# Sample projections in column groups, and a later or earlier place for casts, norms and closings

**Trace summary.** One profiled execution on the slowest core, in us unless ns is written; L12 is line 12 of the kernel. 1 busy time (PEld: TensorE's weight loads), 2 busy tenths in 40 slices (PEclk: granted clock), 3 DMA queues, 4 the chain that ended last, 5 costly groups with the idle time before them and its releaser, 6 DMA issues.

```text
span 1956.1 us, 34043 instructions; the slowest of 8 cores (1948.2 to 1956.1 us)
## 1 busy us (share of the span) xinstructions
PE 1911.5 (98%) x10164; PEld 939.9 (48%) x10164; DVE 1094.9 (56%) x2067; ACT 834.9 (43%) x1705; POOL 445.5 (23%) x877
## 2 busy tenths in 40 slices
PE   5999999999999999999999999999999999999998
PEld 2444454444444444444787444444444444444443
DVE  6765665755754761773485277257437716733542
ACT  3653544544544541561454065145325505522431
POOL 3343433433431210220121032012102202200100
PEclk9999999999999999999999999999999999999999
DMA  8875676786899971783475178258527716733521
GB/s 156 182 157 135 95 165 137 132 178 139 133 159 284 297 220 54 223 251 102 135 245 161 67 228 238 96 158 246 146 91 248 231 55 199 232 119 112 156 78 67
DMA packets 148454, 318.28 MB, mean 163 GB/s; under 512 B 72664, under 2 KB 74528, under 8 KB 148272
## 3 DMA queue, kind: packets, MB, share of 16 engines
q1 hardware_dynamic: 138896, 282.54, 49.2%
q0 software_dynamic: 9376, 33.56, 12.0%
HBM read 281.64 MB, written 77.34 MB: 184 GB/s over the span
## 4 chain that ended last, share of the span: by engine, by line
PE 93%; DMA 2%; DVE 2%; issue 1%; ACT 1%; POOL 1%; DVEq 0%; POOLq 0%; ACTq 0%; SPq 0%
PE RR L646 14%; PE GA L646 13%; PE GB L646 12%; PE GB L668 11%; PE RR L668 6%; PE GA L668 6%; PE GB L588 4%; PE GA L588 4%; PE GA L593 4%; PE GB L593 3%; PE GA L607 2%; PE GB L607 2%; PE GB L643 1%; PE PX L643 1%; PE GA L643 1%; PE RR L643 1%
## 5 line engine op out<-in xcount | busy, mean ns | idle before, releaser
L1016 DVE SCALAR_TENSOR_TENSOR yc<-tmp,cvec,yc 128x512 f32<-128x512 f32 x256 | 192.3, 751 | 249.5 <-ACT yc L1277 245.8
L646 PE MATMUL RR<-hT,slab 128*128 128x512 bf16 x1232 | 278.5, 379 | 1.5 <-ACT po L1087 1.5
L646 PE MATMUL GA<-hT,slab 128*128 128x512 bf16 x1232 | 278.5, 379 | 0.1
L646 PE MATMUL GB<-hT,slab 128*128 128x512 bf16 x1120 | 253.1, 379 | 0.0
L1434 POOL COPY tmp<-halo_f 128x2 f32<-128x2 f32 x256 | 123.4, 482 | 463.8 <-DVE yc L1020 463.8
L646 PEld LDWEIGHTS RR<-hT,slab 128*128 128x128 bf16 x1232 | 120.5, 98 | 147.1 <-issue 2.0
L1020 DVE SCALAR_TENSOR_TENSOR yc<-tmp,cvec,yc 128x512 f32<-128x512 f32 x256 | 190.2, 743 | 0.8
L646 PEld LDWEIGHTS GA<-hT,slab 128*128 128x128 bf16 x1232 | 120.3, 98 | 145.9 <-issue 1.3
L961 DVE TENSOR_SCALAR st_y<-st_y 128x1 f32<-128x1 f32 (+1 forms) x32 | 4.9, 153 | 325.7 <-ACT junk L1257 325.7
L646 PEld LDWEIGHTS GB<-hT,slab 128*128 128x128 bf16 x1120 | 109.6, 98 | 132.1
L1247 ACT ACTIVATE qrot<-yc 128x512 bf16<-128x512 f32 x256 | 162.0, 633 | 17.6 <-DVE yc L1020 17.5
(11 more groups left out here) (390 smaller groups left out, 3207.8 us busy)
## 6 DMA issues: line engine op xcount, KB each, us to landing
slab<-wug_d SPq DMA_DIRECT2D x256, 512.0 KB, 5.0
f_d<-po SPq DMA_DIRECT2D x32, 512.0 KB, 4.8
wug_d<-w_ug POOLq DMA_DIRECT2D x32, 512.0 KB, 6.4
xr<-xp SPq DMA_DIRECT2D x32, 512.0 KB, 7.7
x_d<-xr SPq DMA_DIRECT2D x32, 512.0 KB, 7.3
xr<-x_d SPq DMA_DIRECT2D x32, 512.0 KB, 5.0
yp<-xr SPq DMA_DIRECT2D x31, 512.0 KB, 2.8
xa<-xp SPq DMA_DIRECT2D x30, 512.0 KB, 5.1
```

The costliest lines, as they stand in the source:

```text
L646: x = e.matmul(pair[:, u * 512:(u + 1) * 512], lhsT=wugv[:, q % NWUG, u, k, :], rhs=hT[:, t % 2, k, 0:512], start=(k == 0), stop=(k == 7))
L1016: e.scalar_tensor_tensor(out=a, in0=up[:, 1:513], scalar=fwc(c, 1), in1=a, op0=ALU.mult, op1=ALU.add).then_inc(s_a1, 1)
```

**Old kernel.**

| | us or share |
|---|---|
| median of 3 executions | 1959.23 |
| lowest to highest | 1958.2 to 2205.5 |
| the profiled execution's own time | 1957.62 |
| span of its slowest core (core 1) | 1956.1 |
| spans of all cores | 1948.2 to 1956.1 |
| TensorE (PE) busy | 1911.5, 98% |
| VectorE (DVE) busy | 1094.9, 56% |
| ScalarE (ACT) busy | 834.9, 43% |
| GpSimd (POOL) busy | 445.5, 23% |
| TensorE on the chain that ended last | 93% |
| mean granted clock of TensorE | 0.999 to 1.000 |

**Reference program.**

```python
h = rms_norm(x, pre_mix_w)
p = h @ w_in                      # 1024 -> 3584 columns: q, k, v, g (512 each), and B, C, hc
q = rotary(q, pos); k = rotary(k, pos) * RET_DK ** -0.5
o, s_new = retention_chunkwise(q, k, v, s_ret)         # 4 heads of 128, chunks of 64 frames
o = rms_norm(o, ret_norm_w) * silu(g)
yc = B * causal_dwconv(C * hc, conv_w)
x = x + rms_norm(concatenate([o, yc]) @ w_out, post_mix_w)
h2 = rms_norm(x, pre_ffn_w)
u = causal_dwconv(h2 @ w_up, ffn_conv_w)
x = x + rms_norm((gelu(u) * (h2 @ w_gate)) @ w_down, post_ffn_w)
```

**Modification.** Four things are changed together.

The sample's k, v, q and g are no longer four projections at four units, each in partitions 0 to 15 of a bank. They are done at unit 3 of tile 2, in one burst of 32 matmuls that takes turns over four groups of 32 columns of the array (`tile_position=(0, 32 * g)`), so that their results stand in partitions 0, 32, 64 and 96. The consumers follow: ScalarE copies q, v and g out, VectorE rotates k at unit 5 and q at unit 9, GpSimd joins them at units 6 and 10.

The product with w_out of the sample takes turns over two groups of columns, one for each half of the output; two copies instead of one bring it out.

The casts of w_up and w_gate go from units 12, 15, 18, 21, 24 to units 3, 7, 11, 14, 17, and that of w_down from unit 27 to unit 20.

The squares, norms, scalings and transposes of the next tile's rows and some steps of tile 0's closing come one to three units later.

```diff
-NSQ = by_tile((16, 17, 29, 31), (1, 3, 9, 11))
-NRM = by_tile((17, 19, 30, 32), (3, 4, 9, 12))
-NPW = by_tile((18, 20, 31, 33), (4, 6, 11, 14))
-NSC = by_tile((19, 23, 31, 33), (5, 7, 11, 15))
-NTR = by_tile((21, 25, 31, 33), (9, 11, 16, 19))
-UGC = (12, 15, 18, 21, 24)
+NSQ = by_tile((16, 17, 29, 31), (2, 3, 11, 13))
+NRM = by_tile((17, 19, 30, 32), (4, 5, 11, 13))
+NPW = by_tile((18, 20, 31, 33), (5, 7, 13, 15))
+NSC = by_tile((19, 23, 31, 33), (6, 8, 13, 15))
+NTR = by_tile((21, 25, 31, 33), (9, 11, 17, 19))
+UGC = (3, 7, 11, 14, 17)
+DNC = 20
-CLOSE1 = {"ld": 0, "sq": 3, "rm": 4, "pw": 4, "nm": 5, "ad": 7, "fs": 8, "fr": 9, "fp": 9, "fc": 11, "xs": 9, "hs": 13}
+CLOSE1 = {"ld": 0, "sq": 3, "rm": 4, "pw": 4, "nm": 7, "ad": 10, "fs": 11, "fr": 12, "fp": 12, "fc": 13, "xs": 12, "hs": 15}
...
             def sample(t, n):
-                if t == ST and n in (1, 3, 6, 9):
-                    kind = {1: "k", 3: "v", 6: "q", 9: "g"}[n]
...
-                    out = R0 if n in (1, 6) else R1
+                if t == ST and n == 3:
+                    e.wait_ge(d_hn[PRE_S % 2], turn_count(PRE_S))
+                    e.wait_ge(s_ev, fin_unit(t - 1, 2) + 1)
+                    e.wait_ge(s_retb, 4 * t)
                     for k in range(8):
-                        x = e.matmul(out[:DEC, :], lhsT=hT_s[:, k, :], rhs=slab[:, SLAB[kind], k, :], start=(k == 0), stop=(k == 7))
-                    x.then_inc(s_spe, 1)
+                        for g, kind in enumerate(("k", "v", "q", "g")):
+                            x = e.matmul((R0, R1)[g % 2][32 * g:32 * g + DEC, :], lhsT=hT_s[:, k, :], rhs=slab[:, SLAB[kind], k, :], start=(k == 0), stop=(k == 7), tile_position=(0, 32 * g))
+                            if k == 7:
+                                x.then_inc(s_spe, 1)
...
-                    for half in range(2):
-                        for k in range(8):
-                            x = e.matmul(RR[:DEC, half * 512:(half + 1) * 512], lhsT=(qT_s[:, k, :] if k < 4 else mix_s[:, k - 4, :]), rhs=slab[:, 7 + half, k, :],
-                                         start=(k == 0), stop=(k == 7))
-                    x.then_inc(s_spe, 1)
+                    for k in range(8):
+                        for half in range(2):
+                            x = e.matmul(RR[32 * half:32 * half + DEC, half * 512:(half + 1) * 512], lhsT=(qT_s[:, k, :] if k < 4 else mix_s[:, k - 4, :]), rhs=slab[:, 7 + half, k, :],
+                                         start=(k == 0), stop=(k == 7), tile_position=(0, 32 * half))
+                            if k == 7:
+                                x.then_inc(s_spe, 1)
...
-                if 1 <= t <= 6 and n == 27:
+                if 1 <= t <= 6 and n == DNC:
                     cast_down(t - 1)
```

More of the change, by code:

```diff
@@ L248, in build_program @@
     hc_g = po[:DEC, 1, 0:512]
+    q_s, g_s = xr[:DEC, 1, 0:512], xr[:DEC, 1, 512:1024]
     st_rs = small[:DEC, 8:20]
@@ L391, in build_program @@
         SD = count("rk rq gs pm S ah rb z c1 c2 c3 c4 c5 mix " + " ".join("h%d p%d a%d q%d r%d b%d o%d m%d" % ((g,) * 8) for g in range(4)) + " dn")
-        SA = count("v th tr rs hc rt g0 g1 g2 g3 fT fc")
+        SA = count("q th tr rs hc rt g0 g1 g2 g3 fT fc")
         SO = count("rk kte rq rp")
-        SE = count("k v q g tr sc kv o E rt f dn0 dn1 dn2 dn3 co")
+        SE = count("k v q g tr sc kv o E rt f0 f dn0 dn1 dn2 dn3 co")
         def freed(t, n):
@@ L761, in sample @@
             def sample(t, n):
[L762 to L765, removed]
+                if t == ST and n in (5, 9):
+                    e.wait_ge(s_sact, SA["q"])
+                    e.wait_ge(*stored(ST - 1, 2)) if n == 5 else e.wait_ge(s_spl, SO["rk"])
+                    rotate(R0[:DEC, :] if n == 5 else q_s, DEC, rot_s[:DEC, 0], rs_1, rs_2, s_sdv)
                 if t == ST and n == 11:
@@ L769, in sample @@
                     e.wait_ge(s_sact, SA["th"])
-                    e.scalar_tensor_tensor(out=gs_s, in0=hc_g, scalar=1.0, in1=R1[:DEC, :], op0=ALU.add, op1=ALU.mult).then_inc(s_sdv, 1)
+                    e.scalar_tensor_tensor(out=gs_s, in0=hc_g, scalar=1.0, in1=g_s, op0=ALU.add, op1=ALU.mult).then_inc(s_sdv, 1)
                 if t == ST + 1 and n == 2:
@@ L1115, in sample @@
                 if t == ST and n == 4:
-                    e.wait_ge(s_spe, SE["v"])
-                    e.activation(out=v_s, in_=R1[:DEC, :], func=AF.Copy).then_inc(s_sact, 1)
-                if t == ST and n == 10:
                     e.wait_ge(s_spe, SE["g"])
+                    e.activation(out=q_s, in_=R0[64:64 + DEC, :], func=AF.Copy).then_inc(s_sact, 1)
+                    e.activation(out=v_s, in_=R1[32:32 + DEC, :], func=AF.Copy)
+                if t == ST and n == 6:
+                    e.activation(out=g_s, in_=R1[96:96 + DEC, :], func=AF.Copy)
                     e.wait_ge(*stored(ST - 1, 3))
-                    e.activation(out=hc_g, in_=R1[:DEC, :], func=AF.Tanh, scale=0.5).then_inc(s_sact, 1)
+                    e.activation(out=hc_g, in_=R1[96:96 + DEC, :], func=AF.Tanh, scale=0.5).then_inc(s_sact, 1)
                 if t == ST and n == 13:
@@ L1140, in sample @@
                     e.wait_ge(s_spe, SE["f"])
-                    put_out(t, 4, DEC, RR)
+                    u = out_unit(t, 4)
+                    e.wait_ge(d_f[u % 2], 16 * (u // 2))
+                    for half in range(2):
+                        x = e.activation(out=po[:DEC, u % 2, half * 512:(half + 1) * 512], in_=RR[32 * half:32 * half + DEC, half * 512:(half + 1) * 512], func=AF.Copy)
+                    x.then_inc(s_ev, 1)
             def extras(t, n):
@@ L1359, in sample @@
             def sample(t, n):
-                if t == ST and n == 3:
+                if t == ST and n == 6:
                     e.wait_ge(s_sdv, SD["rk"])
@@ L1364, in sample @@
                     e.tensor_tensor(out=heads(kte_s), in0=heads(rs_k), in1=te_t[:DEC, 0, :].unsqueeze(2).broadcast_to([DEC, H, 128]), op=ALU.mult).then_inc(s_spl, 1)
-                if t == ST and n == 8:
+                if t == ST and n == 10:
                     e.wait_ge(s_sdv, SD["rq"])
```

**Outcome.** Run time went up by 1.7%.

The kernel became slower: 1992.95 us (median of four executions, 1987.89 to 1999.16) against 1960.1 us for the kernel before, beside it on the same chip. The ratio is 1.0173, 95% interval 1.0153 to 1.0193. The prediction was 1950.6 us, in a range of 1945.5 to 1956. (One execution of before in which a die's clock was disturbed, 2205.5 us, is left out of the ratio.)

A forecast was written before the change was run, and what follows sets the result against it. The prediction took TensorE to bound the kernel in the mixing stage: 1959.2 - 7.1 (column groups) - 2 (waits) + 0.5 (tighter q chain) = 1950.6 us, with a range of 1945.5 to 1956.

The forecast's parts named there:

- the squares come one unit later. I count 2 us of gain there: Late mixing stage: w_down's cast at unit 20 ends before the output stores, squares come one unit later; 2 us gained.
- The forecast's other side: Mixing stage: casts from unit 3 on meet next rows' loads; a 2.6 us wait in each of six tiles, 15.6 us, 1968 us.
- The gain from putting the sample's projections into column groups: Sample's projections in mixing stage: burst of 32 matmuls gains 5.4 us, w_out in two groups 1.7 us; together 7.1 us.
- The cost of the tighter chain behind q: Mixing stage, from q's rotation at unit 9 to the transposes at unit 12: 0.5 us lost.
- The wait that moving the casts was to remove: Late mixing stage: TensorE waited 3.3 us for ScalarE's copy of kT, 2.6 us of it once, behind the next row's squares.

**Why the prediction was wrong.**

**The forecast was 1950.6 us and the kernel took 1993 us.** The step that failed was "the squares come one unit later. I count 2 us of gain there": the later norms of the next tile's rows were taken as slack given to a waiting ScalarE. They were a cost, and the largest term of all: with them and the closings of tile 0's rows back at their old places the same kernel took 1947.7 us.

**The main cause: the later norm steps took away what held a cast back, and delayed the row loads into it.** The steps of each engine are placed by the 36 units of a tile's program. GpSimd's power of the third row's statistic moved from unit 11 to 13. At unit 11 it would have stood ahead of the cast moved there and made it wait for the row's squares. Without it, two casts go out close together (1.14 us for both to be issued in tile 3, 5.3 us apart in tile 2), just around the load of the fourth row, which then takes 9 to 13 us instead of about 5. VectorE, in order, waits for that row's squares (4.43 us in tile 3) ahead of the product of the retention scores with their mask; TensorE waits for that product, 29.7 us over six tiles, and runs at a lower clock after each wait, which cost about 12 us more (an estimate: 32.3 us of loss in the stage, less 27.8 us of added waits, plus 7.2 us of saved matmuls). Put back alone, that one number brought the ratio to the kernel before from 1.0173 to 1.0051; with the casts alone put back it was 1.0052. With all norm and closing steps put back and the casts still early the kernel took 1947.7 us, ratio 0.9963 (0.9948 to 0.9977).

**What remains of the norms' cost.** With the casts at their old units and the norms late, the ratio is still 1.0052. The first two rows are scaled a unit later, so the last two loads go out later, while VectorE meets the last row's statistic at nearly the same point of its program (unit 13 instead of 12). The later load also goes out just behind the cast of unit 12 in five of six tiles and takes 5.7 to 8.1 us, where the kernel before took 3.7 to 4.9. Waits of at most 2.0 us stay, 11.0 us in total against 3.8, and the clock falls behind two of the six. Four waits of 0.7 us for VectorE's `ret_b`, 2.8 us in total, are there with the late norms and closings and gone without them. With the early casts kept and the first two rows' steps put back alone, the ratio was 1.0109 (1.0051 to 1.0167), with executions at 1966 and at 1987 us.

**The forecast's other side, that casts from unit 3 on meet the loads of the next rows and make TensorE wait, named the place but not the condition.** Its price was 2.6 us a tile, 1968 us in all; the waits were 3.3 to 6.7 us and came with a clock loss that it left out. And with the early casts alone in the kernel before, no cost was seen: 1952.98 us, ratio 1.0002 (0.9978 to 1.0025). A collision of this size needed the late norms.

**The gain from putting the sample's projections into column groups was foreseen rightly, in its size on TensorE.** The burst of 32 matmuls takes 1.84 us to the next work, where four pieces had taken 7.3; the product with w_out takes 1.83 us where it took 3.55. That is 7.2 us against a forecast of 7.1. The Trainium skill, "TensorE: Matmul & The Clock Gate", section "Part 3: Packing small matmuls — row/col tiling", says that small matmuls placed on different tiles run concurrently in the same array; this trace agrees, with 32 in 1.84 us, 58 ns each.

**The cost of the tighter chain behind q was undersized.** The shorter distance from q's rotation to the sample's transposes at unit 12 was put at 0.5 us of loss. The transposes wait 1.8 to 2.0 us for GpSimd's joined q, so 7.2 - 1.9 = 5.3 us are left. With the column groups alone the medians of that kernel and the one before differ by 4.1 us, which their interval (0.9960 to 1.0022) does not tell from nothing, and between the kernel with groups and early casts and the one with early casts alone by 5.3 us (1947.68 and 1952.98).

**The wait that moving the casts was to remove is gone; its worth in time is not resolved.** The forecast took w_down's cast away from the end-of-tile stores so that TensorE's wait for ScalarE's kT, 3.3 us on the core it read, would shrink. On the eight cores of the kernel before this wait was 0.8 to 3.7 us; in the changed kernel it is at most 0.2 us, with the early casts alone at most 0.5, and with the casts alone put back 0.9 to 3.7. The early casts alone brought medians 2.6 us apart, which their interval does not tell from nothing.

**Left open.** The later steps of the closings of tile 0's rows were never moved by themselves. The waits for the mask product stand in tiles 1 and 2 too (6.7 and 4.5 us), where no closing runs, so the closings are not needed for these waits; whether they add to the cost later is not shown.

**What to carry to other kernels.**

A step that waits, in the program of an engine that also issues DMAs, is a gate for the DMAs behind it. Before moving such a step later, look at what stands behind it, and where each freed transfer will meet a load that something needs soon. "Later" gives slack only to the engine that had to wait; if the step frees a buffer, the load behind it becomes late by as much, and the engine that waits for it may be at the same place in its program as before. Move one group of steps at a time: here late norms and closings cost about 14 us by themselves and early casts nothing, and the two together cost about 38 us over the kernel with the column groups alone.

**What the runs showed of the hardware.**

The clock can fall after a short wait, and not only the length of the wait decides. In the kernel with the casts put back, a wait of 1.93 us of a TensorE that had been at clock 1.00 was followed by a mean granted clock of 0.57 over 3 us, while a wait of 2.03 us in the same execution (at 365 us) left it at 1.00. A wait of 2.10 us in the kernel with one power put back, one of 2.6 us in the kernel before and its wait of 0.41 us at 141.8 us (window 138 to 144 us) left it at 1.00 too. The eight waits of 2.8 us and more that the profiled cores show in tiles 1 to 6, the changed kernel's six of 3.3 to 6.7 us among them, were all followed by the lower level. So these waits cost more than their own length: over the six of the changed kernel, 29.7 us, about 11.7 us by the sums of the first stage, or some 2 us each. In windows of 2 us TensorE was busy at the lower level for about 26 us in all, which would be 13 us of loss if all of that took twice as long.

A cast of weights to bf16 in memory (1 MB read) slows a 512 KB load issued after it, even though another engine issues it from another queue. With two casts out within 2.8 us before the load, or one 2.8 us before and one 2.6 us behind, the load took 9.25 to 12.83 us (changed kernel). With one cast 2.4 to 2.8 us before and the next at least 4 us behind, it took 7.75 to 10.2 us (one power put back), and with one cast 2.4 to 3.0 us before and none close behind, 5.7 to 8.1 us (casts put back, five of six tiles). A load that went out first was slowed less: with two casts 0.8 us behind it, it took 4.8 to 6.6 us (first two rows put back, five of six tiles), and with the next cast 4.1 to 5.7 us behind, 3.7 to 4.9 us (kernel before). The Trainium skill, "DMA: Bandwidth & Descriptors", section "Issuing engines are not separate DMA queues", has it that they run on the same DMA engines and interleave; these loads agree.
